# Own rows loaded transposed, their norm applied behind the projections, in a hybrid attention and pooling block

### Which function is being tuned?

```python
def rms_norm(x, g):
    y = x * lax.rsqrt(jnp.mean(x * x, axis=-1, keepdims=True) + 1e-5)
    return y * g

def diff_attention(q, k, v, lam):
    # q, k: (B, S, 4 heads, 2, 64), v: (B, S, 4, 128)
    ...
        attn = jax.nn.softmax(s1, axis=-1) - lam * jax.nn.softmax(s2, axis=-1)
        outs.append(jnp.einsum('bhqk,bhkv->bhqv', attn, vh[:, :, :end]))
    ...

def causal_multiscale_pool(u, pool_w, pool_scale):
    for g, w in enumerate((2, 4, 8, 16)):
        # mean of the last w positions of group g, minus the token, times pool_w[g]
    ...
h = rms_norm(x, norm1_g)
proj = h @ w_in                       # (1024, 1024) @ (1024, 2048): q | k | v | u
a = rms_norm(diff_attention(q, k, v, lam), subln_g) * (1.0 - lam0)
p = causal_multiscale_pool(u, pool_w, pool_scale)
x = x + jnp.concatenate([a, p], axis=-1) @ w_out
h2 = rms_norm(x, norm2_g)
x = x + (jax.nn.silu(h2 @ w_gate) * (h2 @ w_up)) @ w_down     # hidden width 2816
return rms_norm(x, final_g)
```

### What does the change do?

- The own rows come in as `x_own` transposed, 128 partitions of 8 x 192 values in one load, and are multiplied by the gain into `hTo` in one VectorE operation, without their root. The transposes on TensorE and the eight copies behind them go.
- Their sums of squares are made by a ScalarE square, a VectorE reduction and a TensorE product with a matrix of ones, which leaves the sum of each column on every partition. GpSimd makes the roots `rs_o`, and VectorE multiplies them into the queries and pool inputs on their way out of PSUM (`scaled_q`, `scaled_u`); before, ScalarE copied these.
- Positions for the mask are made on GpSimd and the mask is formed earlier; `q_pos` is loaded ahead of x. Rows that were broadcast by the load are laid out on 128 partitions by the host.
- The order of some work moves: the roots of all rows are spread after five of eight blocks of keys (2, 0); one block of keys, not two, stands ahead of the first scores; the wait for the value weights and the pool inputs stands behind the third block of attention products; the splitting of `w_out` moves by some blocks on ScalarE and VectorE.

```diff
+        lam_in = at("lam_in", RD + 12 * KIB, [4, HD])
+        lam_pr = at("lam_pr", RD + 13 * KIB, [2, HD])
+        ms_o = at("ms_o", RD + 14 * KIB, [OWN])
+        ss_o = at("ss_o", RD + 15 * KIB, [OWN])
+        xo = at("xo", RD + 16 * KIB, [KD, OWN])
+        xo_sq = at("xo_sq", RD + 22 * KIB, [KD, OWN])
...
+        WO_AFTER = {0: (0,), 2: (1, 2), 4: (3,), 6: ()}
...
-            for j in range(2):
-                sp.dma_start(xo[0:OTILE, j, :], x_own[j * OTILE:(j + 1) * OTILE, :]).then_inc(xo_here[j], 16)
+            sp.dma_start(xo[:, :, :], x_own).then_inc(xo_here, 16)
             load_wk23(2)
+            sp.dma_start(qpos[:, 0:1], q_pos).then_inc(qpos_here, 16)
             for t in range(NT):
                 load_x(t)
             load_wq(0)
-            sp.dma_start(kpos[:, :], k_pos.to_broadcast([P, SEQ])).then_inc(consts_here, 16)
-            sp.dma_start(qpos[:, 0:1], q_pos).then_inc(consts_here, 16)
-            sp.dma_start(lam_in[:, :, :], lam.to_broadcast([P, 4, HD])).then_inc(consts_here, 16)
+            sp.dma_start(lam_in[:, :, :], lam).then_inc(consts_here, 16)
             sp.dma_start(sub_gain[:, 1:2], subln_col).then_inc(consts_here, 16)
...
+            nc.gpsimd.memset(ones[:, :], 1.0).then_inc(ones_set, 1)
+            nc.gpsimd.iota(kpos[:, :], pattern=[[1, SEQ]], base=0, channel_multiplier=0,
+                           allow_small_or_imprecise_dtypes=True).then_inc(kpos_set, 1)
...
-            rows = slice(0, OTILE)
-            gp.wait_ge(sq_o, 1)
-            gp.wait_ge(sq_o_v, 1)
-            root(ss_o[rows, :], ms_o[rows, :], rs_o[rows, :], D, pow_o, rows)
+                nc.gpsimd.tensor_tensor(rs, ms, mhalf[:, 0:ms.shape[-1]], ALU.pow).then_inc(done, 1)
+
             for ts in (slice(0, 4), slice(4, 6), slice(6, 8)):
                 gp.wait_ge(sq_x, ts.stop)
                 root(ss_x[:, ts], ms_x[:, ts], rs_x[:, ts], D, pow_x)
+                if ts.stop == 6:
+                    gp.wait_ge(ms_o_ready, 1)
+                    nc.gpsimd.tensor_tensor(rs_o[:, :], ms_o[:, :], mhalf[:, :], ALU.pow).then_inc(pow_o, 1)
...
-            act.wait_ge(xo_here[0], 16)
-            nc.scalar.activation(xo_junk[0:OTILE, :], xo[0:OTILE, 0, :], ACT.Square,
-                                 accum_out=ss_o[0:OTILE, 0:1]).then_inc(sq_o, 1)
+            act.wait_ge(xo_here, 16)
+            nc.scalar.activation(xo_sq[:, :, :], xo[:, :, :], ACT.Square).then_inc(sq_o, 1)
             high_wk23(2)
-            for t in range(4):
-                square_x(t)
-            for b in range(2):
-                act.wait_ge(xo_mm, b + 1)
-                for i in range(2):
-                    k = 2 * b + i
-                    nc.scalar.activation(hTo[:, k, :], bank(XO_BANK + b)[:, i * OWN:(i + 1) * OWN], ACT.Copy,
-                                         scale=g1c[:, k:k + 1]).then_inc(hto_a, 1)
-            for t in range(4, NT):
+            for t in range(NT):
                 square_x(t)
             high_h(0)
...
-                high_wo(d // 2)
+                for i in WO_AFTER[d]:
+                    high_wo(i)
...
+            def scaled_q(first, last):
+                ve.wait_ge(q_mm, last + 1)
+                ve.wait_ge(pow_o, 1)
+                for h in range(first, last + 1):
+                    nc.vector.tensor_tensor(runs(qT[:, h, :]), runs(bank(Q_BANK)[:, block_cols(h)]),
+                                            runs(rs_o[:, :])[:, :, HALO:SEEN], ALU.mult).then_inc(qt_ready, 1)
+
+            def scaled_u(g):
+                ve.wait_ge(u_mm, g + 1)
+                b, i = divmod(g, 2)
+                seen = u_cols(g)
+                nc.vector.tensor_tensor(runs(uT[b][:, i, :])[:, :, seen], runs(bank(U_BANK[b])[:, i * OWN:(i + 1) * OWN])[:, :, seen],
+                                        runs(rs_o[:, :])[:, :, seen], ALU.mult).then_inc(u_ready, 1)
...
-            ve.wait_ge(xo_here[1], 16)
-            nc.vector.tensor_tensor_reduce(out=xo_junk_v[0:OTILE, :], in0=xo[0:OTILE, 1, :], in1=xo[0:OTILE, 1, :],
-                                           scale=1.0, scalar=0.0, op0=ALU.mult, op1=ALU.add,
-                                           accum_out=ss_o[0:OTILE, 1:2]).then_inc(sq_o_v, 1)
-            ve.wait_ge(pow_o, 1)
-            for i in range(2):
-                nc.vector.tensor_scalar(xo[0:OTILE, i, :], xo[0:OTILE, i, :], rs_o[0:OTILE, i:i + 1], None,
-                                        ALU.mult).then_inc(xon_ready, 1)
+            ve.wait_ge(xo_here, 16)
+            nc.vector.tensor_tensor(hTo[:, :, :], xo[:, :, :], g1c[:, :].rearrange("p (k o) -> p k o", o=1).to_broadcast([P, KD, OWN]),
+                                    ALU.mult).then_inc(hto_ready, 1)
+            ve.wait_ge(sq_o, 1)
+            nc.vector.reduce_sum(ss_o[:, :], xo_sq[:, :, :].rearrange("p k n -> p n k"), mybir.AxisListType.X).then_inc(sum_o, 1)
             low_wk23(2)
-            for b in range(2, 4):
-                ve.wait_ge(xo_mm, b + 1)
-                for i in range(2):
-                    k = 2 * b + i
-                    nc.vector.tensor_scalar(hTo[:, k, :], bank(XO_BANK + b)[:, i * OWN:(i + 1) * OWN], g1c[:, k:k + 1], None,
-                                            ALU.mult).then_inc(hto_v, 1)
+            ve.wait_ge(so_mm, 1)
+            nc.vector.tensor_scalar(ms_o[:, :], bank(SO_BANK)[:, 0:OWN], 1.0 / D, NORM_EPS, ALU.mult, ALU.add).then_inc(ms_o_ready, 1)
+            ve.wait_ge(qpos_here, 16)
+            ve.wait_ge(kpos_set, 1)
+            nc.vector.tensor_scalar(mask[:, :], kpos[:, :], qpos[:, 0:1], MASKED, ALU.is_gt, ALU.mult).then_inc(mask_ready, 1)
             for t in range(SPLIT, NT):
                 late_h(t)
             low_h(0)
             for h in range(2):
                 for half in range(2):
                     scaled_kt(h, half)
-            ve.wait_ge(consts_here, 16 * 4)
-            nc.vector.tensor_scalar(mask[:, :], kpos[:, :], qpos[:, 0:1], MASKED, ALU.is_gt, ALU.mult).then_inc(mask_ready, 1)
+            scaled_q(0, 0)
+            ve.wait_ge(consts_here, 16 * 2)
...
             low_h(1)
+            scaled_q(1, 1)
             combine(0)
             low_wk23(3)
             scaled_kt(2, 0)
             scaled_kt(2, 1)
             mask_max(1)
             low_h(2)
+            scaled_q(2, 3)
...
+            scaled_u(0)
             mask_max(3)
             low_h(5)
+            scaled_u(1)
             combine(3)
+            scaled_u(2)
             low_t(2)
+            scaled_u(3)
...
                 if d == 1:
                     pooling(2)
                     pooling(3)
+                if d == 3:
+                    low_wo(0)
+                    low_wo(1)
                 if d == 5:
-                    ve.wait_ge(y_hi, G)
-                    for g in range(G):
-                        nc.vector.scalar_tensor_tensor(out=mix_lo[:, H + g, :], in0=bank(Y_BANK)[:, block_cols(g)],
-                                                       scalar=pscale[:, g:g + 1], in1=mix_hi[:, H + g, :].bitcast(F32),
-                                                       op0=ALU.mult, op1=ALU.subtract).then_inc(y_lo, 1)
-                if d >= 3:
-                    low_wo(d // 2 - 1)
-            low_wo(3)
+                    low_y()
+                    low_wo(2)
+                    low_wo(3)
...
-            def transpose_own():
-                pe.wait_ge(xon_ready, 2)
-                for b in range(4):
-                    for i in range(2):
-                        for a in range(2):
-                            c0 = i * OWN + a * OTILE
-                            tr = nc.tensor.transpose(bank(XO_BANK + b)[:, c0:c0 + OTILE], xo[0:OTILE, a, block_cols(2 * b + i)],
-                                                     ident[0:OTILE, 0:OTILE])
-                    tr.then_inc(xo_mm, 1)
+            def own_sums():
+                pe.wait_ge(sum_o, 1)
+                pe.wait_ge(ones_set, 1)
+                nc.tensor.matmul(bank(SO_BANK)[:, 0:OWN], ones[:, :], ss_o[:, :], start=True, stop=True).then_inc(so_mm, 1)
...
             first_keys()
-            pe.wait_ge(hto_a, 2)
-            keys(2, 0)
-            pe.wait_ge(hto_v, 4)
+            own_sums()
+            keys(2, 0, 0, 5)
             spread_roots(0)
-            pe.wait_ge(hto_a, 4)
             spread_roots(1)
+            keys(2, 0, 5)
             queries(0)
             pe.wait_ge(rs_row_ready, 2)
-            keys(2, 1, 0, 2)
+            keys(2, 1, 0, 1)
             scores(0)
             pe.wait_ge(qt_ready, 1)
             queries(1)
-            keys(2, 1, 2)
+            keys(2, 1, 1)
             scores(1)
...
             att_h(1)
-            pe.wait_ge(wv_here, 16)
-            pe.wait_ge(u_ready, G)
             for d in range(2, KD):
+                if d == 2:
+                    pe.wait_ge(wv_here, 16)
+                    pe.wait_ge(u_ready, G)
...
+    def spread(a):
+        return lay(np.broadcast_to(a, (P, *a.shape[1:])))
...
```

(73 more changed lines are left out.)

### What does the profiler show before the change?

The page is one execution under the profiler, slowest core; times in us unless marked ns, Lnnn a source line. Parts: engine busy times, 40 slices in busy tenths (PEclk is TensorE's granted clock), DMA queues, the critical chain, the costliest instruction groups (busy, mean ns, idle before and its releaser), DMA issues.

```text
span 251.5 us, 3014 instructions; the slowest of 8 cores (241.4 to 251.5 us)
## 1 busy us (share of the span) xinstructions
PE 229.9 (91%) x1166; PEld 189.1 (75%) x1166; DVE 167.0 (66%) x209; ACT 137.7 (55%) x168; POOL 8.0 (3%) x23
## 2 busy tenths in 40 slices
PE   7699979699999989699999799899999999999990
PEld 7588767577868878699997678688888888777670
DVE  0395450889957761513528689999987787978833
ACT  2583687534825553032245349974786676676612
POOL 1000112100000000000001010000000000000002
PEclk9889999999999999799999999999999999999998
DMA  5999999992503999924008999999999999996002
GB/s 63 332 341 237 326 321 258 193 327 93 167 3 100 251 313 337 328 90 169 0 0 216 314 305 353 341 345 337 335 345 350 350 331 335 357 343 222 4 0 83
DMA packets 12046, 59.84 MB, mean 238 GB/s; under 512 B 1856, under 2 KB 1984, under 8 KB 7168
## 3 DMA queue, kind: packets, MB, share of 16 engines
q1 hardware_dynamic: 12032, 59.65, 74.7%
HBM read 59.12 MB, written 0.52 MB: 237 GB/s over the span
## 4 chain that ended last, share of the span: by engine, by line
PE 55%; DMA 21%; DVE 9%; SPq 8%; issue 3%; ACT 2%; POOL 1%; POOLq 0%; DVEq 0%
PE PS L866 10%; PE PS L868 10%; PE PS L867 10%; PE PS L872 9%; DMA xn<-x_all 9%; DMA dn_raw<-w_dn 8%; DMA wv<-w_v 5%; SPq L256 4%; PE PS L971 4%; PE PS L946 3%; PE PS L927 2%; DVE gu_low L753 2%; SPq L246 2%; PE PS L1044 2%; DVE wo_low L747 2%
## 5 line engine op out<-in xcount | busy, mean ns | idle before, releaser
L753 DVE TENSOR_TENSOR gu_low<-gu_raw,gu_high 128x2048 fp32r<-128x2048 f32 x22 | 50.0, 2287 | 8.1 <-ACT gu_high L504 8.1
L504 ACT CAST gu_high<-gu_raw 128x2048 fp32r<-128x2048 f32 x22 | 41.9, 1914 | 17.7 <-DMA gu_raw<-w_gu 15.6
L866 PE MATMUL PS<-gu_high,h2T_hi 128*128 128x512 f32 x80 | 31.6, 395 | 1.4 <-DVE gu_low L753 1.4
L867 PE MATMUL PS<-gu_low,h2T_hi 128*128 128x512 f32 x80 | 31.2, 390 | 0.0
L868 PE MATMUL PS<-gu_high,h2T_lo 128*128 128x512 f32 x80 | 31.2, 390 | 0.0
L815 DVE TENSOR_TENSOR dn_low<-dn_raw,dn_high 128x2048 fp32r<-128x2048 f32 x11 | 25.2, 2290 | 2.3 <-ACT dn_high L522 2.1
L522 ACT CAST dn_high<-dn_raw 128x2048 fp32r<-128x2048 f32 x11 | 21.1, 1915 | 6.4 <-DMA dn_raw<-w_dn 6.4
L866 PE MATMUL PS<-xT_hi,wk_high 128*128 128x512 f32 x60 | 24.1, 401 | 0.3 <-ACT hTo L460 0.3
L867 PE MATMUL PS<-xT_lo,wk_high 128*128 128x512 f32 x60 | 23.4, 390 | 0.0
L868 PE MATMUL PS<-xT_hi,wk_low 128*128 128x512 f32 x60 | 23.4, 390 | 0.0
L866 PE MATMUL PS<-attT_hi,xn_hi 128*128 128x512 f32 (+2 forms) x48 | 17.5, 364 | 3.5 <-DMA wv<-w_v 2.5
(11 more groups left out here) (157 smaller groups left out, 425.2 us busy)
## 6 DMA issues: line engine op xcount, KB each, us to landing
gu_raw<-w_gu SPq DMA_DIRECT2D x22, 1024.0 KB, 19.6
dn_raw<-w_dn SPq DMA_DIRECT2D x11, 1024.0 KB, 16.9
xn<-x_all SPq DMA_DIRECT2D x8, 512.0 KB, 21.2
wo_raw<-w_out SPq DMA_DIRECT2D x4, 1024.0 KB, 11.7
xT_raw<-x_cols SPq DMA_DIRECT2D x7, 512.0 KB, 9.1
wq<-w_q SPq DMA_DIRECT2D x4, 512.0 KB, 18.5
wu<-w_u SPq DMA_DIRECT2D x4, 512.0 KB, 4.8
wv<-w_v SPq DMA_DIRECT2D x1, 2048.0 KB, 11.7
```

Source lines behind the costliest of these rows:

```text
L504: nc.scalar.copy(gu_high[c % 2][:, ks, :], gu_raw[c % GU_SLOTS][:, ks, :]).then_inc(gu_hi, 1)
L753: nc.vector.tensor_tensor(gu_low[c % GU_SLOTS][:, ks, :], gu_raw[c % GU_SLOTS][:, ks, :], gu_high[c % 2][:, ks, :].bitcast(F32), ALU.subtr ...
L866: nc.tensor.matmul(dst, a_hi, b_hi, start=start, stop=False)
L867: nc.tensor.matmul(dst, a_hi, b_lo, start=False, stop=False)
```

### How fast was the old version?

| | |
|---|---|
| median time | 253.3 us |
| profiled execution | 253.29 us, span of its slowest core 251.5 us |
| spans of the eight cores | 241.4 to 251.5 us |
| TensorE (PE) busy | 229.9 us (91%) |
| VectorE (DVE) busy | 167.0 us (66%) |
| ScalarE (ACT) busy | 137.7 us (55%) |
| GpSimd (POOL) busy | 8.0 us (3%) |
| DMA | 59.84 MB, mean 238 GB/s |

### What was expected?

TensorE was to bound the first 146 us, then share the limit with the weight stream. Terms summed to -0.6 us at the end of attention, with 1.4 us more gained at the sub-norm: 251.3 us, range 247.5 to 254.3.

### What happened to the run time?

Change in run time: +11.3%.

The changed kernel takes 281.1 us (median of 11 runs, 278.99 to 282.08); in the same comparison the kernel before took 252.5 us (median of 10). The ratio is 1.1128, with a 95% interval of 1.1088 to 1.1168: 28.6 us slower. The prediction was 251.3 us.

What follows compares the result with a forecast made beforehand.

Steps and rivals of the forecast that it cites:

- the list of losses: Up to the end of attention: 2.0 us low clock, 0.9 us moved products and query scaling, 1.4 us third pool input.
- scaling the queries on VectorE: Ahead of the scores: scaling the queries on VectorE was to cost 0.2 us.
- Own rows on 128 partitions: At the start: a load over 128 partitions may bring x about 0.8 us earlier.
- The removed transposes: Before 45 us: their saving becomes idle time, TensorE stands still some 6 us, and the low clock after it loses about 2 us.
- The moved products of keys: Three key products moved behind the first scores were to cost 0.7 us.
- The last pool input: In attention: the third pool input waits for a VectorE copy behind the combination of head 3, losing about 1.4 us.
- The moved wait for the value weights: In the attention products: the 2.46 us wait goes, with about 1.6 us of low clock behind it, together 4.1 us.
- The splitting of `w_out`: At the sub-norm: two wo_low pieces (4.48 us) leave its way, ending a 1.54 us wait and more; 1.4 us counted.

### Why was the prediction wrong: a GpSimd instruction without a price?

The kernel became 28.6 us slower (281.1 us against 252.5, ratio 1.1128 with an interval of 1.1088 to 1.1168) because the roots of the own rows are now taken by a GpSimd power over 192 columns, where the kernel before took them over two. That one instruction lasts 31.0 us. The last roots of all rows are queued behind it on GpSimd, and keys, queries and scores wait for these; TensorE stands idle for 34.2 us. Two runs show it from both sides. The power alone, added to the kernel before with nobody reading its result, lengthened the mean span of a core by 29.7 us (281.4 us for the kernel). The changed kernel with the same roots made on ScalarE, 0.37 us for a logarithm and 0.36 us for an exponential, took 250.5 and 251.9 us, 29 to 31 us less than with GpSimd. With the power only moved behind the last roots, these came on time, but TensorE waited 23.7 us for the scaled queries, and the four cores of that run with an undisturbed clock still spanned 274.8 us in the mean against 276.1 us: the length counts, not the place.

The step of the prediction that failed is the list of losses. It counted 0.2 us for scaling the queries on VectorE and left out the making of the roots that they are scaled with; it had no term for GpSimd at all, which was busy 3% of the time before. The operation went from two values for each partition to 192, since the product with ones leaves every sum on every partition. The price stood in the trace of the kernel before, in the timeline of GpSimd:

```profile
37.06 1.04 POOL L349 TENSOR_TENSOR rs_x<-ms_x,mhalf 128x4 f32<-128x4 f32 x1
...
40.37 0.70 POOL L349 TENSOR_TENSOR rs_x<-ms_x,mhalf 128x2 f32<-128x2 f32 x1
```

Four columns take 1.04 us and two take 0.70, so a column costs 0.17 us and 192 of them about 33 us; 31.0 were measured. The Trainium skill, GPSIMD Engine Reference, section 3.1 (Elementwise: side-by-side cycle accounting), describes an elementwise operation there as a software loop on each core, and gives 4497 ns for an addition over 2048 columns. The trace agrees that time grows with the columns, but the power is far dearer than that addition, which no run here times: 31.0 us for 192 columns.

The other steps, judged in the changed kernel and in the one with the roots on ScalarE:

- Own rows on 128 partitions bring x 0.8 us earlier: not shown either way. The last block of x reached ScalarE at 42.91 us in the changed kernel and at 43.02 us before on the slowest cores, and at 41.6 and 42.3 us in the mean over eight cores, but the cores of one kernel lie 2.4 and 6.8 us apart.
- The removed transposes turn into idle time while the last roots are awaited, and the clock falls behind it: right. With the roots on ScalarE TensorE waited 5.5 us on the slowest core, then ran 2.9 us at a granted clock of 0.51, the lower level of 1.2 GHz. Counted were 2 us of loss. Keeping TensorE busy through the wait, by products that nobody reads, shortened the way to the scores by 1.3 us in the mean over the cores (that kernel took 253.7 us, as these products overran the arrival of the roots by 2.8 to 4.3 us), and in the changed kernel the way from the last spread to the queries was 2.2 us longer than with TensorE kept busy (4.75 us against 2.53).
- The moved products of keys cost 0.7 us: too small. That counts one block of three products, but three blocks, nine products, moved behind the last spread. They take 2.2 us at the full clock, in the kernel with TensorE kept busy, and 4.0 us in the changed kernel. In return a wait of 1.25 us for the scaled keys went on the slowest core, for which the prediction had no term.
- The last pool input waits about 1.4 us for a VectorE copy: right, 1.34 to 1.35 us on every core of the changed kernel. Together with the low clock, the moved products and the scaling, the stage from the last roots to the first attention product was to lose 4.3 us; it lost 4.7 us in the changed kernel (52.0 us against 47.2) and 3.6 us with the roots on ScalarE. That the total is near is in part luck, as the two errors about the keys nearly cancel.
- The moved wait for the value weights gains 4.1 us: too large, and in part by another way. The slowest core's stage is shorter by 4.2 us in both kernels, but that core had waited longest: the eight cores of the kernel before waited 0.8 to 2.5 us, only four of them lost the full clock behind it, and in the mean the stage is 2.1 us shorter in the changed kernel and 2.3 us with the roots on ScalarE. With the wait back in its old place, and the roots on ScalarE, TensorE waited at most 1.6 us there, the clock stayed up, the stage was 1.6 us longer and the mean span 0.7 us. The rest of the gain comes, as far as the traces go, from attention starting 1.6 us later behind the last keys, while the weights land about half a us later; it gives back what the wait for the last pool input had lost.
- The splitting of `w_out` leaves the way of the norm: right, that stage is 1.8 us shorter on the slowest core and 2.4 us in the mean. The prediction counted on 1.4 us of it at the end, as full DMA queues would hold back the rest. In the mean the way from the transposes of the heads to the end became 1.5 us longer in the changed kernel and 0.6 us with the roots on ScalarE; no run tested whether the queues are the reason.

Without the missing term the total is near, though single terms are not, so in part by luck: 251.3 us were forecast, and the kernel with the roots on ScalarE took 250.5 and 251.9 us.

### What carries over to other kernels?

Before a sum is made, list each operation whose shape a change alters, on idle engines too, and price it from two rows of the same operation with different widths: slope times the new width. An engine that is 3% busy can still hold the critical path if what waits behind it in its queue is needed. A sum broadcast to all partitions by a product with ones is cheap for TensorE (0.59 us here), but it widened the step behind it from 2 columns to 192. Such a step belongs on an engine where 192 columns cost 0.4 us for each operation, as on ScalarE here.

### What was not expected of the hardware?

- A GpSimd power costs 0.16 us for each column of 128 partitions ((31.01 - 1.03) / 188), 31.02 us on constants and 31.01 us on real sums. A logarithm and an exponential on ScalarE over the same 128 x 192 values took 0.37 and 0.36 us.
- In the kernel before, four of the eight cores lost the full clock of TensorE behind a wait of 1.85 to 2.46 us for the value weights (0.57 over the next 3.9 us on the slowest core), and four kept it behind 0.81 to 1.92 us: one lost it behind 1.85 us and another kept it behind 1.92. Behind 5.52 us, with the roots on ScalarE, it was 0.51 over the next 2.9 us.
- A float32 product of 128x128 by 128 columns is two passes, 0.228 us in all, in the records (36 products, 72 passes, 8.20 us).
